# A hybrid decoder layer on eight cores: the embedding's steps, the gate's weights and the copies of the outputs take other places in the order

### Which function is being tuned?

```python
def reference(x, p, norm_g, w_in, ..., w_out, ple_norm_g, w_ple_gate, w_ple):
    u = rmsnorm(h, norm_g[l])                                  # h: 1024 x 1024, fp32
    z = jnp.einsum('bsd,de->bse', u, w_in[l])
    (rg_x, rg_gate, fq, fk, fv, ff, f_gate,
     mq, mk, mv, mi, mf, mo, m_gate) = jnp.split(z, splits, axis=-1)
    y_rg = rglru(rg_x, ...) * jax.nn.silu(rg_gate)
    y_fox = forgetting_attention(fq, fk, fv, ff, ...) * jax.nn.silu(f_gate)
    y_ml = mlstm(mq, mk, mv, mi, mf, mo, ...) * jax.nn.silu(m_gate)
    y = jnp.concatenate([y_rg, y_fox, y_ml], axis=-1)
    h = h + jnp.einsum('bse,ed->bsd', y, w_out[l])
    gate = jax.nn.sigmoid(jnp.einsum('bsd,de->bse', rmsnorm(h, ple_norm_g[l]), w_ple_gate[l]))
    h = h + gate * jnp.einsum('bsp,pd->bsd', p[l], w_ple[l])
```

### What was edited?

- The four `ple` steps leave the row of beside steps (40 steps now) and the `main` ring. Their weights come through the `own` ring and are split by GpSimd; the steps stand behind the residual's transposes, two after each half. Their sums stay in PSUM (`pO`, `pV`), and the end reads them there; two copies by ScalarE go.
- Of the 16 gate chunks, 11 instead of 8 have buffers of their own. Three of those are loaded at the start of beside and split in its middle; the other eight are issued in turn with ring loads from step 28 on, where before all eight were issued in a row. Five instead of eight go through the ring.
- The heads' scores stand two or three steps apart instead of three.
- `y_out` and `y_low` of the last fox half stand ahead of the split at the same step (34 instead of 38), and the copies of probabilities and maxima too stand ahead of the splits. The gate's splits of `late` chunks are spread over steps 31 to 35, the table load and the loop over the transposes; the ring's five come after that loop.

```diff
@@ -40,24 +40,31 @@
-TAIL = [("in", 4, k) for k in range(4, KD)] + [("in", 5, k) for k in range(KD)] + [("ple", h, k) for h in range(2) for k in range(KP)]
-TAIL += [("w_out", r, 1) for r in (8, 9)] + [("w_out", r, 0) for r in (8, 9)]
-TAIL += [("w_out", r, h) for r in (10, 11, 0, 1, 2, 3, 4, 5) for h in range(2)]
+TAIL = [("in", 4, k) for k in range(4, KD)] + [("in", 5, k) for k in range(KD)]
+TAIL += [("w_out", r, h) for r in (8, 9, 10, 11, 0, 1, 2, 3, 4, 5) for h in range(2)]
 TAIL += [("w_out", r, h) for h in range(2) for r in (6, 7)]
 N_TAIL = len(TAIL)
-TAIL += [("w_gate", r, h) for r in (2, 6, 3, 7) for h in range(2)]
-
-TAIL_LAST = {3: 1, KD + 3: 2, KD + KP + 3: 3, KD + 2 * KP + 3: 4}
-T_GATE = N_MAIN + len(TAIL) - 8
-
-SPLIT_AT = {**{0: 2, 1: 3}, **{n - 1: n for n in range(4, N_TAIL)}}
-LATE = [("w_gate", r, h) for r in (0, 4, 1, 5) for h in range(2)]
+
+H_ORDER = [i // 2 + KD // 2 * (i % 2) for i in range(KD)]
+GATE = [(r, h) for r in H_ORDER[:4] for h in range(2)] + [(r, h) for h in range(2) for r in H_ORDER[4:]]
+
+EARLY, N_LATE = 3, 11
+LATE = [("w_gate", r, h) for r, h in GATE[:N_LATE]]
+LOW_POOL = (3, 5, 7, 9)
+LOW_DVE = tuple(n for n in range(N_LATE) if n not in LOW_POOL)
+TAIL += [("w_gate", r, h) for r, h in GATE[N_LATE:]]
+T_GATE = N_MAIN + N_TAIL
+N_GATE = len(TAIL) - N_TAIL
+
+TAIL_LAST = {3: 1, KD + 3: 2}
+
+SPLIT_AT = {0: (2,), 1: (3,), 3: (4,), 4: (5,), 7: (6, 7), 10: (8, 9), 11: (10, 11), 12: (12, 13), **{n - 1: (n,) for n in range(14, N_TAIL)}}
 OWN_STEPS = [("in", g, k) for g in range(4) for k in range(KD)] + [("in", 4, k) for k in range(4)]
 
-O_RG = 4 * KD
+O_RG, O_PLE = 4 * KD, len(OWN_STEPS)
+OWN_STEPS += [("ple", h, k) for h in range(2) for k in range(KP)]
 BESIDE = [("own", O_RG + j) for j in range(4)] + [("tail", n) for n in range(N_TAIL)]
 N_BESIDE = len(BESIDE) - 4
-H_ORDER = [i // 2 + KD // 2 * (i % 2) for i in range(KD)]
@@ -68,7 +75,12 @@
-SCORES_AT = (7, 10, 13, 16, 19, 22, 25, 28)
+SCORES_AT = (7, 10, 12, 15, 17, 20, 22, 25)
+PT_AT = (*SCORES_AT[1:], 28)
+AV_AT = (*(i + 1 for i in SCORES_AT[1:]), 30)
+
+EARLY_AT = {14: 0, 17: 1, 19: 2}
+LATE_AT = {31: (3,), 32: (4,), 33: (5,), 35: (6,)}
@@ -130,12 +142,13 @@
+    order += [("late", n) for n in range(EARLY)]
     for i, (kind, n) in enumerate(BESIDE):
-        if (kind, n) == ("tail", N_TAIL - RING):
-            order += [("late", n) for n in range(len(LATE))]
         order.append(("main", N_MAIN + n + RING) if kind == "tail" else ("own", n + OWN_RING))
+        if SCORES_AT[-1] <= i < SCORES_AT[-1] + N_LATE - EARLY:
+            order.append(("late", EARLY + i - SCORES_AT[-1]))
     order += [("main", N_MAIN + n + RING) for n in range(N_TAIL, len(TAIL))]
@@ -179,9 +192,11 @@
-        late_h = [at(f"late_h{i}", [P, HALF], FR, RK + 4 * KB * i) for i in range(len(LATE))]
-        late_l = [at(f"late_l{i}", [P, HALF], FR, RK + 4 * KB * i + 2 * KB) for i in range(len(LATE))]
-        late_raw = [at(f"late_raw{i}", [P, HALF], F32, RK + 4 * KB * i + 2 * KB) for i in range(len(LATE))]
+        late_at = [(28 * KB, 44 * KB), (48 * KB, 52 * KB), (56 * KB, 60 * KB)]
+        late_at += [(RK + 4 * KB * i, RK + 4 * KB * i + 2 * KB) for i in range(N_LATE - EARLY)]
+        late_h = [at(f"late_h{i}", [P, HALF], FR, a) for i, (a, b) in enumerate(late_at)]
+        late_l = [at(f"late_l{i}", [P, HALF], FR, b) for i, (a, b) in enumerate(late_at)]
+        late_raw = [at(f"late_raw{i}", [P, HALF], F32, b) for i, (a, b) in enumerate(late_at)]
...
-                    sp.wait_ge(s_sc, FOX_H)
+
+                    sp.wait_ge(*((s_mu, 5 * NB - 1) if n < EARLY else (s_sc, FOX_H)))
...
-            for n in range(0, len(LATE), 2):
+            for n in LOW_POOL:
                 g.wait_ge(s_lh, n + 1)
                 g.tensor_tensor(late_l[n][:, :], late_raw[n][:, :], late_h[n][:, :], ALU.subtract).then_inc(s_lsp, 1)
@@ -485,23 +503,29 @@
-                elif name == "ple":
-                    if b == 0 and a == 0:
-                        pe.wait_ge(s_ot, 5)
-                        pe.wait_ge(s_pTl, 1)
-                    elif b == 0:
-                        pe.wait_ge(s_kn, NB + 1)
-                    last = step((pO, pA0)[a][:, :], pT_h[:, b, :], pT_l[:, b, :], hi[:, :], lo[:, :], b == 0, b == KP - 1)
...
                     if a == 8:
 
-                        pe.wait_ge(*((s_ple, 2), (s_ot, 7))[b])
+                        pe.wait_ge(*((s_kn, NB + 1), (s_ot, 7))[b])
                     pe.wait_ge(s_yl, 1 if a >= 8 else 2 if a < 4 else 3 if a < 6 else 4)
                     last = step(pA[b][:, :], yh[a // 4][:, a % 4, :], yl[a // 4][:, a % 4, :], hi[:, :], lo[:, :], a == 8, a == 7)
                     if a == 7:
...
+
+            def ple_step(h, k):
+                j = O_PLE + KP * h + k
+                pe.wait_ge(s_osp, j + 1)
+                if k == 0:
+
+                    pe.wait_ge(*((s_fo, 5), (s_yl, 4))[h])
+                if h == 0 and k == 0:
+                    pe.wait_ge(s_pTl, 1)
+                hi, lo = slot(("own", j))
+                last = step((pO, pV)[h][:, :], pT_h[:, k, :], pT_l[:, k, :], hi[:, :], lo[:, :], k == 0, k == KP - 1)
+                if k == KP - 1:
+                    last.then_inc(s_pl, 1)
@@ -789,48 +812,44 @@
-            extra = {6: [lambda: ml_y_transposes()], 5: [lambda: k_transposes(NB - 1)], 20: [lambda: rg_gate_transposes()],
-                     29: [lambda: fox_y_transposes(0)], 38: [lambda: fox_y_transposes(1)]}
-            for h, i in enumerate(SCORES_AT):
-                extra.setdefault(i, []).append(lambda h=h: scores(h))
-                extra.setdefault(i + 3, []).append(lambda h=h: probs_transposes(h, 0))
-                extra.setdefault(i + 3, []).append(lambda h=h: probs_transposes(h, 1))
-                extra.setdefault((*SCORES_AT, i + 4)[h + 1] + 1, []).append(lambda h=h: fox_head(h))
-            for i in range(N_BESIDE):
+            extra = {6: [lambda: ml_y_transposes()], 5: [lambda: k_transposes(NB - 1)], 15: [lambda: rg_gate_transposes()],
+                     25: [lambda: fox_y_transposes(0)], 34: [lambda: fox_y_transposes(1)]}
+            for h in range(FOX_H):
+                extra.setdefault(SCORES_AT[h], []).append(lambda h=h: scores(h))
+                extra.setdefault(PT_AT[h], []).append(lambda h=h: probs_transposes(h, 0))
+                extra.setdefault(PT_AT[h], []).append(lambda h=h: probs_transposes(h, 1))
+                extra.setdefault(AV_AT[h], []).append(lambda h=h: fox_head(h))
+            for i in range(len(BESIDE)):
                 for job in extra.get(i, ()):
                     job()
                 beside(i)
-            for i in range(N_BESIDE, N_BESIDE + 4):
-                beside(i)
-
-
-            for r, bank in enumerate((pT, pC)):
+
+            def h_transposes(r):
                 pe.wait_ge(s_h, r + 1)
                 for i in range(4):
                     k = 4 * r + i
-                    last = tp(bank[:, i * P:(i + 1) * P], ht[:, k * P:(k + 1) * P], ident)
+                    last = tp((pT, pC)[r][:, i * P:(i + 1) * P], ht[:, k * P:(k + 1) * P], ident)
                 last.then_inc(s_ht, 1)
 
-
-            def gate_step(n, h):
-                k = H_ORDER[n]
-                if n < KD // 2:
-                    pe.wait_ge((s_lsp, s_lsd)[h], n + 1)
-                    hi, lo = slot(("late", 2 * n + h))
+            h_transposes(0)
+            ple_step(0, 0)
+            ple_step(0, 1)
+            h_transposes(1)
+            ple_step(1, 0)
+            ple_step(1, 1)
+
+            for m, (k, h) in enumerate(GATE):
+                n = H_ORDER.index(k)
+                if m < N_LATE:
+                    pe.wait_ge(*((s_lsp, LOW_POOL.index(m) + 1) if m in LOW_POOL else (s_lsd, LOW_DVE.index(m) + 1)))
+                    hi, lo = slot(("late", m))
                 else:
-                    n_w = T_GATE + 2 * (n - KD // 2) + h
-                    pe.wait_ge(s_msp, n_w + 1)
-                    hi, lo = slot(("main", n_w))
+                    pe.wait_ge(s_msp, T_GATE + m - N_LATE + 1)
+                    hi, lo = slot(("main", T_GATE + m - N_LATE))
                 pe.wait_ge(s_hl, n + 1)
-                return step(pS[:, half(h)], hT_h[:, k, :], hT_l[:, k, :], hi[:, :], lo[:, :], n == 0, n == KD - 1)
-
-            for n in range(KD // 2):
-                for h in range(2):
-                    gate_step(n, h)
-            for h in range(2):
-                for n in range(KD // 2, KD):
-                    last = gate_step(n, h)
-                last.then_inc(s_gp, 1)
+                last = step(pS[:, half(h)], hT_h[:, k, :], hT_l[:, k, :], hi[:, :], lo[:, :], n == 0, n == KD - 1)
+                if n == KD - 1:
+                    last.then_inc(s_gp, 1)
 
@@ -1119,66 +1138,58 @@
-            def ple_out(h):
-                act.wait_ge(s_tu, 3 + h)
-                af(ple[h][:, :], (pO, pA0)[h][:, :], ACT.Copy).then_inc(s_ple, 1)
+            def late_hi(*chunks):
+
+                for n in chunks:
```

(198 more changed lines are left out.)

### What does the profiler show before the change?

How to read it: one execution, slowest core, us unless ns; L and a number is a source line. 1 busy time by engine, 2 the same in 40 slices (tenths; PEclk the granted TensorE clock), 3 DMA queues, 4 the chain that set the end, 5 groups by cost and what they waited for, 6 DMA issues and landing times. The chain is left out here.

```text
span 400.4 us, 4831 instructions; the slowest of 8 cores (395.9 to 400.4 us)
## 1 busy us (share of the span) xinstructions
PE 376.9 (94%) x1760; PEld 297.1 (74%) x1760; DVE 213.7 (53%) x396; ACT 197.9 (49%) x348; POOL 82.4 (21%) x83
## 2 busy tenths in 40 slices
PE   1999999999999999998999999999999899999684
PEld 0888878777867768776878887888886677878463
DVE  2652654706988726934631124332259866678464
ACT  3666570537559257269301023132165575636574
POOL 0100547421000455300000003654820000000220
PEclk9999999999999999999999999999999999999899
DMA  6989944111101222003200034312416343354941
GB/s 184 315 267 328 298 146 122 61 54 52 27 27 52 72 61 80 1 2 115 96 0 0 2 108 154 98 61 87 138 34 217 120 135 105 119 166 133 286 160 52
DMA packets 24055, 45.42 MB, mean 113 GB/s; under 512 B 2912, under 2 KB 3296, under 8 KB 24032
## 3 DMA queue, kind: packets, MB, share of 16 engines
q1 hardware_dynamic: 23328, 44.43, 35.4%
q10 hardware_dynamic: 704, 0.69, 0.6%
HBM read 44.58 MB, written 0.52 MB: 113 GB/s over the span
## 5 line engine op out<-in xcount | busy, mean ns | idle before, releaser
L430 PE MATMUL pA<-main_h,xh 128*128 128x512 f32 x184 | 76.4, 415 | 0.0
L432 PE MATMUL pA<-main_h,xl 128*128 128x512 f32 x184 | 72.1, 392 | 0.0
L1212 DVE TENSOR_TENSOR main_l<-main_raw,main_h 128x512 fp32r<-128x512 f32 x88 | 60.9, 719 | 20.7 <-ACT main_h L849 20.4
L431 PE MATMUL pA<-main_l,xh 128*128 128x512 f32 x184 | 71.8, 390 | 0.0
L416 POOL CAST own_h<-own_raw 128x512 fp32r<-128x512 f32 x36 | 26.4, 734 | 195.6 <-DMA own_raw<-in_w_own 195.5
L849 ACT ACTIVATE main_h<-main_raw 128x512 fp32r<-128x512 f32 x88 | 51.5, 623 | 16.2 <-DMA main_raw<-in_w_all 9.3
L418 POOL TENSOR_TENSOR own_l<-own_raw,own_h 128x512 fp32r<-128x512 f32 x36 | 49.5, 1374 | 2.9
L432 PEld LDWEIGHTS pA<-main_h,xl 128*128 128x128 f32 x184 | 34.6, 188 | 7.7
L431 PEld LDWEIGHTS pA<-main_l,xh 128*128 128x128 f32 x184 | 34.7, 188 | 7.0 <-issue 1.0
L430 PEld LDWEIGHTS pA<-main_h,xh 128*128 128x128 f32 x184 | 34.6, 188 | 6.9 <-issue 1.0
L430 PE MATMUL pA<-xh,main_h 128*128 128x512 f32 x64 | 27.4, 428 | 0.0
(11 more groups left out here) (346 smaller groups left out, 738.4 us busy)
## 6 DMA issues: line engine op xcount, KB each, us to landing
main_raw<-in_w_all SPq DMA_DIRECT2D x40, 256.0 KB, 4.1
own_raw<-in_w_own SPq DMA_DIRECT2D x36, 256.0 KB, 2.7
main_raw<-in_w_out SPq DMA_DIRECT2D x24, 256.0 KB, 2.8
xraw<-in_xT SPq DMA_DIRECT2D x16, 256.0 KB, 8.2
xn<-in_x SPq DMA_DIRECT2D x8, 512.0 KB, 8.1
main_raw<-in_w_own SPq DMA_DIRECT2D x12, 256.0 KB, 3.8
late_raw<-in_w_gate SPq DMA_DIRECT2D x8, 256.0 KB, 8.0
main_raw<-in_w_gate SPq DMA_DIRECT2D x8, 256.0 KB, 8.8
```

The source lines that it names most:

```text
L430: mm(bank, st_h, mv_h, start=first, stop=False)
L431: mm(bank, st_h, mv_l, start=False, stop=False)
L432: return mm(bank, st_l, mv_h, start=False, stop=last)
L1212: v.tensor_tensor(main_l[i][:, :], main_raw[i][:, :], main_h[i][:, :], ALU.subtract).then_inc(s_msp, 1)
```

### How fast was the old version?

| | before |
|---|---|
| three runs, us | 404.33, 423.33, 427.72 |
| median, us | 423.33 |
| the profiled execution, us | 402.4 |
| its span on the slowest core, us | 400.4 (the eight cores: 395.9 to 400.4) |
| mean granted TensorE clock of the cores | 0.988 to 0.996 |
| PE busy | 376.9 us, 94% |
| DVE, ACT, POOL busy | 53%, 49%, 21% |
| HBM read | 44.58 MB, 113 GB/s over the span |

### What was predicted before the run?

The prediction took TensorE to bound the kernel. Gains of 2.0, 1.4, 1.7 and about 0.8 us sum to 5.9; from 402.4 us profiled and 404.33 fastest timed, this gave about 397.5 us, range 393.5 to 416.

### Faster or slower?

The kernel now needs 1.4% less time.

| | before | after |
|---|---|---|
| the runs that the ratio goes by, us | 404.33, 406.34 | 397.97, 399.20, 400.68, 401.02 |
| median of all runs, us | 414.83 (four runs, 404.33 to 427.72) | 399.94 |
| ratio | 1 | 0.9863 (95% interval 0.9825 to 0.990) |
| the profiled execution, us | 402.4 | 399.2 |
| spans of the eight cores, us | 395.9 to 400.4 | 387.3 to 397.4 |

The changed kernel is 1.4% faster, some 5.5 us (4.1 to 7.1 by the interval). Programs on all eight cores run some per cent longer in some of their executions, whatever the kernel; 423.33 and 427.72 us were such ones, so the medians don't measure the change and the ratio goes by the others.

A forecast was written before the change was run, and what follows sets the result against it.

The forecast's parts named there:

- the base that it subtracted from: Whole kernel: the 402.4 us profiled execution and the fastest timed 404.33 us, from which winning 5.9 us gives about 397.5.
- the term of 2.0 us for the wait for the low fox copy: Before w_out's end: of TensorE's 3.0 us wait for the low part, about 1 us stays and 2.0 us is won.
- TensorE bounds the kernel: Whole kernel: TensorE is busy 94% of the span; only its idle time and slow stretch in the last 30 us can be won.
- The slow clock behind the wait goes: Eight matmuls behind the low copy's wait ran at half clock, taking 3.2 us; a short wait wins 1.4 us.
- Ple fills 1.7 us of idle time around the transposes: Around the residual's addition and transposes, TensorE was idle 1.7 us; twelve ple matmuls now fill this.
- Fewer splits in the gate's loop win 0.8: Gate's stretch: TensorE was idle 1.2 us, parts of a 2.2 us wait for hT_l; fewer splits win about 0.8.
- Heads two steps apart give back some tenths: Attention heads: their chain is little shorter than the work between, so closer spacing may lose some tenths of a us.
- The sum, 5.9 us: Last 30 us: the gains of 2.0, 1.4, 1.7 and about 0.8 us together.
- The strongest way to the slower side: Late chunks land later than reckoned, ScalarE stands still, TensorE waits and drops its clock longer; the kernel takes 408 us.

### Why the prediction forecast too low a time and mis-sized its terms, though the kernel became faster

**The main cause of the measured 1.4%** is the order in which ScalarE and VectorE do splits of weight chunks (copying a chunk to a high and a low part) and the small copies that TensorE waits for. It shows at two places of about the same size.

The first is the gate's splits behind w_out. Two kernels that differ in this order alone, both with eight gate chunks in buffers of their own and none loaded early, had ratios to the kernel before of 0.9913 with the order of before and 0.9847 with the new one. Behind w_out the new order was 2.6 us shorter, over the whole 2.8 (error 0.7). The transposes' small copies no longer stand behind splits of chunks that are still on their way, and the ring's splits no longer stand among them. Loading three chunks early on top of that gained 1.0 us behind w_out and nothing that shows in the ratio (0.9863 with it).

The second is the place of the last fox copies (the attention's output) ahead of the last w_out split: put back, w_out ended 2.4 us later (error 0.8), ratio 0.9934 instead of the changed kernel's 0.9863. The four ple steps, moved into the gap between w_out's last matmul and the gate's first, are the smallest part: put back alone they cost 0.9 us of 80, with an error of 0.7, ratio 0.9876.

With the whole handling of the gate's chunks put back the loss was 3.0 us, with the copies 2.3 and with ple 0.9. These add up to more than the 4.6 us that the traces show between the two kernels, counted from VectorE's first maximum of the attention to the end. So they overlap, or the change has costs of its own; the later landing of w_out chunks, below, is a likely one, but no run isolates it.

Two steps of the prediction failed: the base that it subtracted from, and the term of 2.0 us for the wait for the low fox copy. Point by point, times in means of the eight cores where nothing else is said:

- *TensorE bounds the kernel, and only idle time and the slow stretch of the last 30 us can be won.* Right. Of 4.6 us won, 2.2 came from the gap between w_out's last matmul and the gate's first and 2.1 from the gate's 16 steps, where TensorE had stood idle or, on four cores, run partly at half the clock.
- *About 1 us of the 3.0 us wait for the low fox copy stays, 2.0 won.* Wrong, and the worst term: 2.8 us stayed on the slowest core, and in the mean of the cores the wait went from 2.1 to 1.7. The prediction reckoned, at 377 GB/s, with three late gate chunks issued from step 28 and looked at no other chunk. The late chunks are issued from step 25, one in turn with each w_out load, and what held ScalarE up was the w_out chunk at step 33, whose split still stands ahead of the copy: it landed 7.6 us after its issue, and w_out loads of this stretch took 5.7 us in the median on the slowest core where they had taken 3.0. The copy had moved ahead of one split only. With the copy one step earlier still, the wait fell to 0.1 us. That the late loads delayed the w_out chunk is read from the queue, and no run moves them.
- *The slow clock behind the wait goes, 1.4 won.* Mostly wrong. The slowest core kept it: behind a wait of 2.8 us its granted clock was 0.62 in the mean over the 4.5 us that followed. The cores with such a stretch ahead of w_out's end went from five to two of eight, at 1.5 us each 0.6 in the mean.
- *Ple fills 1.7 us of idle time around the transposes.* The idle time was there and is gone, but most of it was not ple's doing. Apart from ple's matmuls the gap went from 3.0 to 0.8 us, which is the transposes; with ple back among the other steps it was 1.6 us, so 0.8 of the 2.2 us is ple's.
- *Fewer splits in the gate's loop win 0.8.* Mis-sized: 2.1 us, 13.5 to 11.4, which leaves nothing idle, as 48 matmuls at 0.233 us are 11.2. The prediction took the busy time of the stretch, 12.21 us, for what can't be won. But the profile gives each of these matmuls 0.39 us where the next one can start after 0.23, so one with a pause behind it shows as busy for longer, and the difference to the length hid some of the idle time.
- *Heads two steps apart give back some tenths.* As measured: from the first maximum to the last fox transposes the time fell by 2.2 us where the four steps taken out are 2.8. The spacing alone is not what did it. With the ple steps back in the row and the new spacing kept, this stretch took 57.8 us against 57.7 before; the other 0.5 us came with taking ple out. No run changes the spacing by itself.
- *The sum, 5.9 us.* Near, by luck: about 5.5 by the ratio (4.1 to 7.1), 4.6 by the traces' means. Two terms were too large by 1.6 and 0.8 us and two too small by 0.5 and 1.3, and these errors largely cancel. The terms that the traces bear out are 0.4, 0.6, 2.2, 2.1 and -0.6, 4.7 in all.
- *From the 402.4 us of the profiled execution and the fastest 404.33, about 397.5 us.* This step failed as a forecast of the time. The two runs that the ratio goes by are at 404.33 and 406.34, and 14 of 16 later ones lie from 403.25 to 406.4; the lone profiled one stood below all of them. With their mean, 405.3, less 5.9 it would have been 399.4, and 399.94 was measured. Against the median then known, 423.33, the number 397.5 also reads as a gain of 26 us, which no term of the sum supports.
- *The strongest way to the slower side, the late chunks landing later than reckoned.* It was a w_out chunk that landed late: on the slowest core the late gate chunk behind it was split without a wait. ScalarE stood still and the clock of that core fell, as feared, but the kernel became faster all the same, since what was saved behind w_out doesn't hang on it.

### What carries over to other kernels?

Where engines work through fixed lists, look at each small copy that the bounding engine needs and ask what stands ahead of it in its list that may still be waiting for a transfer. Here the order of such copies and the gate's splits was worth 2.6 us behind w_out, while loading three chunks early was worth 1.0 us there and nothing in the timed ratio. When a wait is taken away, follow the queue to the next item at once: the last fox copy moved one step earlier alone won 1.2 us and lost them again to VectorE's next splits, and with those moved behind the residual's addition too the ratio went from 0.9863 to 0.9792 (0.9753 to 0.983, which just meets the interval of the changed kernel, 0.9825 to 0.990). Measure such changes from an event inside the kernel that comes after the starting loads: TensorE's wait for those ran from 5.2 to 9.5 us over the cores of one execution.

### What did the runs show of the hardware?

- ScalarE and VectorE did their instructions strictly in the order of their lists: in the changed kernel, on its slowest core, a copy whose transposes had been done for 3 us waited for a split that waited 1.54 us for a transfer. The Trainium skill says the same (PSUM — Partial Sum Buffer, Engine vs sequencer instructions: the queues of ScalarE, VectorE and GpSimd are strict FIFOs), and the trace agrees: 3.6 us from the fox transposes to their copy.
- VectorE's low split of 128x512 took 0.69 us alone, but 1.11 us when it began at 368.82 beside a GpSimd subtraction of 1.29 us that had begun at 368.10 (core 0 of the kernel with the last fox copy one step earlier). The Trainium skill (SBUF — State Buffer, SBUF: two separate sides) states that a VectorE operation with two SBUF inputs and a GpSimd operation that reads SBUF take a shared pair of ports in turn, each for the whole instruction. The trace is near that: the split ended 0.54 us behind GpSimd's end at 369.39, somewhat less than the 0.69 it takes alone.
- TensorE's clock fell from 2.4 to 1.2 GHz within 0.9 us of the end of waits of 2.8 and 3.0 us in the changed kernel and stayed up behind waits of 2.2 us on two other cores. Before, it fell within 1.3 us of the end of waits of 1.9 to 3.1 us on five cores, and not on one with 1.9; on that one and the two others, with 0.9 and 1.6, it fell 6 to 7 us later, after further waits of 1.1 to 1.9 us for the residual's sum. With the last fox copy one step earlier it fell on two cores (granted clock 0.56 over 374.1 to 378.0 on core 6), where PE had waited 0.7 and 0.9 us for splits and 0.8 us for the sum, and not on another with the same 0.7 and 0.8. So the length of one wait doesn't tell it; a fall in w_out's row cost about 1.5 us.
